# One program instead of three, half-height gate matmuls, an early half of the output projection, and value copies on ScalarE

## The chip, the cores and the metric

The kernel runs on the 8 cores of one Trainium2 chip, one program per core, without any exchange between cores. Each core has five engines with an instruction stream of their own: TensorE (PE; PEld is its weight load), VectorE (DVE), ScalarE (ACT), GpSimd (POOL) and SyncE (SP, which here only issues DMAs). The engines meet through semaphores alone. The metric is the device time of the slowest core in microseconds, and the median of several executions is quoted.

## The reference

One decoder layer on 2048 prompt tokens and on one new token for each of 8 samples. Two branches share one input projection and one output projection.

```python
h = rmsnorm(x, norm_pre_mix); u = h @ w_in                      # 1024 -> 2560
xl, gl, q, k, v = split(u, [512, 512, 512, 512, 512])
# recurrence: causal depthwise conv of 4 taps, then per 64-wide block two gates
xc = conv(xl); xb = xc.reshape(b, s, 8, 64)
r  = sigmoid(einsum('bsni,nij->bsnj', xb, lru_w_a) + b_a)
ig = sigmoid(einsum('bsni,nij->bsnj', xb, lru_w_x) + b_x)
log_a = -8 * r * softplus(-lru_L); a = exp(log_a)
hs = scan(a, sqrt(-expm1(2 * log_a)) * (ig * xc))               # h_t = a_t h_{t-1} + b_t
lru_out = hs * gelu(gl)
# attention: 4 heads, two softmaxes a head (64 wide), values 128 wide
w = softmax(rope(q1) @ rope(k1).T / 8) - lam * softmax(rope(q2) @ rope(k2).T / 8)
att_out = rmsnorm(w @ v) * subln_g * 0.8
x = x + rmsnorm(concat(lru_out, att_out) @ w_out)
x = x + rmsnorm((silu(h2 @ w_gate) * (h2 @ w_up)) @ w_down)     # h2 = rmsnorm(x), 2816 wide
x = x + rmsnorm(sigmoid(x @ ple_gate) * (p @ ple_proj))
```

The new tokens use 512 cached keys and values each, found through a page table, and a stored state of the recurrence. The outputs are the layer's result, the new k and v rows and the final states.

## The kernel before

**Work of a core.** Core c owns 256 prompt tokens and one sample. It computes xl, k and v for all columns up to its own (2050 columns with the sample and padding, features on partitions, in 5 groups of 410 columns), and q, gl and all that follows for its own 258 columns. Every product is done in three matmuls on a high and a low part of both operands: ScalarE writes the high part of a weight block (`split_hi`, L260 and L267), VectorE, or GpSimd for five blocks, the low part (`split_lo`, L273; `split_lo_pool`, L278). `products` (L166) issues the three matmuls.

**Three stages.** `project`, `attend` and `feed` each open a block of their own. A block gives each engine its stream, and at its end all five engines wait for each other before any of them starts the next one: these are the two meeting points inside the program.

**Project.** TensorE goes through 12 jobs a group (4 of xl, 4 of k, 4 of v; 24 matmuls each) with four PSUM banks `acc`. After jobs 2 to 5 it runs a gate step (`gate`, L800): two float32 matmuls of 128x128 by 410 columns, one for each gate, on block-diagonal weights that a memset and four DMAs lay out. ScalarE takes each job out of PSUM (`evacuate`) and, for each gate step, computes two tanh from PSUM (L542, L543), one tanh and one exp (L545, L546). It also squares the next group's x (L507), which GpSimd sums before it splits weights. In group 0 the splits of the kept weights stand between these. After the last group come the own columns of q and gl, and the v jobs of the last group.

**Attend.** A unit is a head and 128 queries; there are 8. In step s TensorE computes the scores of unit s+1 (`scores`, L1182: 12 matmuls for a half of the keys, on 64 rows each, alternating between the two score maps, which lie on different halves of the rows), turns the softmax weights of unit s-1 by 128x128 transposes (L1192) and multiplies by the values (L1213). VectorE adds the mask and takes maxima (`masked`, L1053), combines the two maps (`combine`, L1073), and in steps 0, 3, 5 and 7 copies the turned values out of PSUM (`values_taken`, L1079). ScalarE computes the exponentials (L954), copies the turned weights (L961) and splits the next head's keys (`keys_hi`, L950), whose low part GpSimd makes (L930). The new sample's attention goes in between as steps `sample(0)` to `sample(8)`. At the end the heads are turned back in two pairs (`heads`, L1255), with three matmuls that only keep TensorE busy (`keep_warm`, L173) between them, and split into `mix`.

**Feed.** Output projection (8 jobs of 24 matmuls on `mix`, whose first four of eight blocks are the recurrence and the last four the heads), norms, the feed-forward and the gated input embedding, with a stream of 512 KB weight chunks.

## Time and profile before

| | us |
|---|---|
| median of 3 executions | 790.61 (788.6 to 790.7) |
| the profiled execution | 795.83 |
| its longest span (core 4) | 793.5 |
| longest span of cores 0 to 3 (core 2) | 784.9 |

| engine (core 4) | busy us | share of the span |
|---|---|---|
| PE | 719.3 | 91% |
| DVE | 495.1 | 62% |
| ACT | 389.1 | 49% |
| POOL | 79.9 | 10% |

The difference between span and time of the profiled execution is what lies before the first and behind the last instruction. A busy share is a mean over stages: on core 2 the projection runs from about 20 to 355 us, attention to about 497, and the rest to 784.9.

### The profile page before, as it was taken

To read this page: it belongs to the slowest core of one execution; us is meant where nothing else is said; L and a number is where in the kernel's file an instruction comes from. 1 tells how busy PE (TensorE), PEld (TensorE's weight loads), DVE (VectorE), ACT (ScalarE), POOL (GpSimd) and SP (SyncE) were. 2 spreads that over 40 slices of the span, in tenths; PEclk is the share of its full clock that TensorE was granted. 3 is DMA by queue.
4 is the path that set the end of the run, shared out by engine and by line. 5 is a ranking of instruction groups with operands and counts; after the bars stand their busy time and mean duration, and the time that the engine had idled before them with its cause. 6 is when DMAs were issued, how large, how long until landed. Compare 5 with 4: busy or idle time off the path is not lost. (4 is left out here: it accounts for less than half of the span.)

```text
span 793.5 us, 11299 instructions; the slowest of 8 cores (778.6 to 793.5 us)
## 1 busy us (share of the span) xinstructions
PE 719.3 (91%) x4546; PEld 669.9 (84%) x4546; DVE 495.1 (62%) x711; ACT 389.1 (49%) x582; POOL 79.9 (10%) x44
## 2 busy tenths in 40 slices
PE   3998999999999999795579999897999999999891
PEld 1998989999999999794367689876999999999791
DVE  3889956756756855923745685266556565544653
ACT  5587176166166256223454656443454444544561
POOL 0044111021011000014201100002000000000200
PEclk8899999999999999886667888998999999999996
DMA  8800490550450424599600230250556555565324
GB/s 250 283 3 4 68 210 11 67 125 8 82 114 5 71 43 129 105 186 186 246 12 11 97 133 1 83 170 28 171 180 184 185 183 187 186 186 185 109 80 54
DMA packets 32932, 91.67 MB, mean 116 GB/s; under 512 B 4656, under 2 KB 14128, under 8 KB 31856
## 3 DMA queue, kind: packets, MB, share of 16 engines
q1 hardware_dynamic: 32240, 88.85, 43.0%
q0 software_dynamic: 640, 2.10, 1.0%
q8 instruction: 36, 0.59, 0.3%
q14 instruction: 16, 0.13, 0.1%
HBM read 79.23 MB, written 10.53 MB: 113 GB/s over the span
## 5 line engine op out<-in xcount | busy, mean ns | idle before, releaser
L166 PE MATMUL acc<-normed,weights_kept 128*128 128x410 f32 x960 | 193.5, 361 | 2.0 <-POOL weights_kept L278 2.0
L166 PEld LDWEIGHTS acc<-normed,weights_kept 128*128 128x128 f32 x960 | 183.2, 193 | 9.0 <-issue 5.7
L273 DVE TENSOR_TENSOR weights<-weights_raw,weights 128x1024 fp32r<-128x1024 f32 x92 | 112.4, 1225 | 112.0 <-ACT weights L267 111.4
L166 PE MATMUL own_acc<-normed_own,weights 128*128 128x258 f32 x1248 | 154.0, 286 | 4.5 <-POOL normed_own L1388 3.1
L166 PEld LDWEIGHTS own_acc<-normed_own,weights 128*128 128x128 f32 x1248 | 152.5, 192 | 6.6 <-issue 3.2
L166 PE MATMUL acc<-normed,weights 128*128 128x410 f32 (+1 forms) x672 | 121.9, 343 | 10.7 <-DVE normed L626 6.6
L267 ACT ACTIVATE weights<-weights_raw 128x1024 fp32r<-128x1024 f32 x92 | 96.9, 1056 | 70.3 <-PE own_acc L166 61.4
L166 PEld LDWEIGHTS acc<-normed,weights 128*128 128x128 f32 x672 | 117.5, 198 | 14.0 <-issue 8.5
L166 PE MATMUL own_acc<-feed_forward,weights 128*128 128x258 f32 x528 | 63.4, 282 | 0.0
L166 PEld LDWEIGHTS own_acc<-feed_forward,weights 128*128 128x128 f32 x528 | 63.3, 189 | 0.0
L1053 DVE CUSTOM_DVE_ANT_0 scores<-scores_ps,mask 128x1024 f32<-128x1024 f32 x32 | 37.9, 1220 | 30.1 <-PE scores_ps L1182 21.7
L1182 PE MATMUL scores_ps<-keys_split,queries 64*128 64x512 f32 x192 | 35.5, 516 | 14.7 <-DVE chunk_maxima L1053 12.5
L479 POOL TENSOR_TENSOR squares<-squares 128x1640 f32<-128x1640 f32 (+1 forms) x8 | 24.2, 3026 | 186.4 <-ACT squares L507 186.1
L1182 PEld LDWEIGHTS scores_ps<-keys_split,queries 64*128 64x128 f32 x192 | 23.2, 248 | 23.0 <-issue 10.1
L1213 PEld LDWEIGHTS out_ps<-values,weights_T 128*128 128x128 f32 x256 | 37.3, 231 | 3.5 <-issue 3.1
L633 DVE SCALAR_TENSOR_TENSOR convolved<-xl_behind_its_past,small_constants,convolved 128x410 f32<-128x410 f32 x60 | 38.8, 646 | 2.1
L1213 PE MATMUL out_ps<-values,weights_T 128*128 128x128 f32 x256 | 39.8, 320 | 0.2 <-ACT weights_T L961 0.2
L526 ACT ACTIVATE xl_behind_its_past<-acc 128x410 f32<-128x410 f32 x20 | 10.2, 511 | 57.9 <-PE acc L166 57.9
L954 ACT ACTIVATE scores<-scores,minus_maximum 128x2048 f32<-128x2048 f32 x16 | 32.0, 1999 | 12.0 <-DVE minus_maximum L1061 11.9
L620 DVE SCALAR_TENSOR_TENSOR x<-x,small_constants,rstd 128x410 f32<-128x410 f32 x40 | 22.9, 640 | 21.7 <-ACT rstd L513 21.5
L961 ACT ACTIVATE weights_T<-turned 128x512 f32<-128x512 f32 x32 | 18.1, 598 | 29.1 <-PE turned L1192 29.1
L800 PE MATMUL gates<-convolved,gate_weights 128*128 128x410 f32 x80 | 30.8, 508 | 0.5 <-DVEq L645 0.5
(226 smaller groups left out, 813.7 us busy)
## 6 DMA issues: line engine op xcount, KB each, us to landing
weights_raw<-weights SPq DMA_DIRECT2D x92, 512.0 KB, 4.4
x<-x SPq DMA_DIRECT2D x20, 410.0 KB, 14.2
weights_kept_raw<-weights SPq DMA_DIRECT2D x12, 512.0 KB, 13.5
scratch_vT<-v_columns SPq DMA_DIRECT2D x20, 205.0 KB, 7.1
scratch_kT<-k_columns SPq DMA_DIRECT2D x5, 820.0 KB, 13.3
keys<-scratch_kT SPq DMA_DIRECT2D x3, 1024.0 KB, 7.1
values_T<-scratch_vT SPq DMA_DIRECT2D x3, 1024.0 KB, 6.5
rope_tables<-rope SPq DMA_DIRECT2D x5, 410.0 KB, 14.0
```

What stands on the lines that cost most here:

```text
L166: ins = nc.tensor.matmul(out, lhs(k, a), rhs(k, b), start=first and k == 0 and i == 0, stop=last and k == n - 1 and i == 2)
L267: nc.scalar.activation(kept_slot(n)[:, 0], raw[n % RAWS][:], ACT.Copy).then_inc(w_hi, 1)
L273: nc.vector.tensor_tensor(w[:, 1], whole, w[:, 0].bitcast(F32), ALU.subtract).then_inc(w_lo, 1)
L479: nc.gpsimd.tensor_tensor(a[:, 0:half], a[:, 0:half], a[:, half:2 * half], ALU.add).then_inc(halved, 1)
L620: ins = V.scalar_tensor_tensor(x[g % 2][:, k], x[g % 2][:, k], gain[:, k:k + 1], rstd[:], ALU.mult, ALU.mult)
L633: link(V.scalar_tensor_tensor(y, xpad[:, c, j:j + G], conv_w[:, c, j:j + 1], y, ALU.mult, ALU.add))
L800: ins = T.matmul(gate_ps[n][:, 0:G], gate_w[:, n, c], xc[:, (LC * g + c) % XC], start=True, stop=True)
L954: A.activation(prob[u % 2][:, c], prob[u % 2][:, c], ACT.Exp, bias=nm[:, u % 2, c:c + 1], scale=QSCALE, accum_out=ls[:, u % 2, c:c + 1]).t ...
L961: A.activation(wT[:, part], wt_ps[n % 2][:], ACT.Copy).then_inc(w_taken, 1)
L1053: V.tensor_tensor_reduce(out=prob[u % 2][:, c, k], in0=s_ps[c][:], in1=mask[:, u % TILES, k], scale=1.0, scalar=-BIG, op0=ALU.add, op1=ALU ...
L1182: ins = T.matmul(s_ps[c][:, 512 * n:512 * n + 512], qq[rows, a, h, t * P:t * P + P], kk[rows, b, half * 1024 + 512 * n:half * 1024 + 512 * ...
L1213: ins = T.matmul(o_ps[:], wT[:, part, j * P:j * P + P], vv[:, t], start=t == 0, stop=t == KEYS - 1)
```

## The change

1. The three functions no longer open blocks: each returns five functions, one per engine, and one block calls them in order. Where the meeting point had kept memory apart, single waits stand now: TensorE waits for the last `evacuate` before the first scores, GpSimd for the last projection job before it fetches the cache pages, VectorE for the gating by gl before its first mask, SyncE for `sample_pe` at 8 before it loads the residual, and TensorE for `mixed_ready` before the second part of the output projection. PSUM banks of `attend` are handed to `feed`.
2. The gate weights of the two gates lie in one 128x128 block per LRU chunk, in opposite quadrants. A gate step is two float32 matmuls on 64 rows each. Each gives one half of both gates, so ScalarE takes them in four activations on 64 partitions instead of two on 128. The memset is gone.
3. In `attend` the copy of the turned values is ScalarE's. The splits of the first four output weight blocks are spread over steps 0 to 3 (ScalarE) and 1 to 4 (VectorE), the load of the fourth block stands behind the third head's keys, and the sample steps come one step later.
4. `lru_half(d)`, d = 0 to 3: the recurrence half of four output jobs (12 matmuls each) runs between the two pairs of heads, in place of `keep_warm`; `feed` adds the other half to the same banks.

```diff
+        with nc.Block() as block:
+            @block.sync
+            def _(sp):
+                for stage in stages:
+                    stage[0](sp)
...
 def project(...):
-    gate_w = room("gate_weights", [P, 2, LC, P])
+    gate_w = room("gate_weights", [P, LC, P])
...
-                pool.memset(gate_w[:], 0.0).then_inc(gate_clear, 1)
...
-                    A.activation(hs[:, c], gate_ps[1][:, 0:G], ACT.Tanh, bias=half_b[:, LC + c:LC + c + 1], scale=0.5)
-                    link(A.activation(r_tanh[:], gate_ps[0][:, 0:G], ACT.Tanh, bias=half_b[:, c:c + 1], scale=0.5))
+                for h, (own, other) in enumerate(((slice(0, HD), slice(HD, P)), (slice(HD, P), slice(0, HD)))):
+                    A.activation(hs[own, c], gate_ps[h][other, 0:G], ACT.Tanh, bias=half_b[own, LC + c:LC + c + 1], scale=0.5)
+                    ins = A.activation(r_tanh[own], gate_ps[h][own, 0:G], ACT.Tanh, bias=half_b[own, c:c + 1], scale=0.5)
+                link(ins)
...
-                    for n in range(2):
-                        ins = T.matmul(gate_ps[n][:, 0:G], gate_w[:, n, c], xc[:, (LC * g + c) % XC], start=True, stop=True)
+                for h in range(2):
+                    rows = slice(h * HD, h * HD + HD)
+                    ins = T.matmul(gate_ps[h][:, 0:G], gate_w[rows, c], xc[rows, (LC * g + c) % XC], start=True, stop=True)
...
 def attend(...):
+            pool.wait_ge(job_done, N_KEPT * GROUPS)
...
+            def values_taken(h, part):
+                n = turns["v", h, part]
+                act.wait_ge(t_done, n + 1)
+                wait_if_any(act, pv_done, 4 * (TILES * h - 1) + part + 1)
+                A.activation(vv[:, 4 * part:4 * part + 4], wt_ps[n % 2][:].rearrange("p (t e) -> p t e", t=4), ACT.Copy).then_inc(v_taken, 1)
...
                     exponentials(s, 0)
+                for v in values_at(2 * s):
+                    values_taken(*v)
...
+            def lru_half(d):
+                if d == 0:
+                    pe.wait_ge(max_done, 4 * UNITS)
+                    pe.wait_ge(lru_lo, 1)
+                if d == 2:
+                    pe.wait_ge(w_taken, took["w"])
+                pe.wait_ge(*lo_ready(C_OUT + d))
+                out = (s_ps[0][:, 512:512 + NOWN], s_ps[1][:, 512:512 + NOWN], wt_ps[0][:, 0:NOWN], wt_ps[1][:, 0:NOWN])[d]
+                products(nc, out, LC, blocks(C_OUT + d), lambda k, part: mix[:, k, part], last=False)
...
-                keep_warm(nc, wt_ps[0][:, 0:G], ones[:], rope[:, 0], 3)
+            for d in range(LRU_FIRST):
+                lru_half(d)
                 heads(1)
...
 def feed(...):
+            pe.wait_ge(mix_ready, 2)
                 for d in range(KD):
                     pe.wait_ge(*lo_ready(C_OUT + d))
                     wait_bank(pe, d)
-                    products(nc, bank(d), KD, blocks(C_OUT + d), lambda k, part: mix[:, k, part]).then_inc(feed_done, 1)
+                w, at = blocks(C_OUT + d), LC if d < LRU_FIRST else 0
+                products(nc, bank(d), KD - at, lambda k, part: w(at + k, part), lambda k, part: mix[:, at + k, part], first=at == 0).then_inc(feed_done, 1)
```

ScalarE at the second gate step of group 0, before (`states` takes the input gate, `recurrence_gate` the other one, `weights_kept` is a weight split):

```order
L260 ACTIVATE weights_kept_76<-weights_kept_raw_88 128x1024 [waits weights_kept_in_5]
L526 ACTIVATE xl_behind_its_past<-acc 128x410 [waits projection_done]
L542 ACTIVATE states<-gates,half_gate_bias 128x410 [waits decay_ready,gates_done]
L543 ACTIVATE recurrence_gate<-gates,half_gate_bias 128x410
L545 ACTIVATE quotient<-recurrence_gate,half_softplus_53 128x410 [waits act_chain_project]
L546 ACTIVATE decay<-recurrence_gate,minus_half_softplus_54 128x410
L507 ACTIVATE squares_98<-x_100 128x820 [waits x_in_1_0]
```

The same place now:

```order
L263 ACTIVATE weights_kept_76<-weights_kept_raw_88 128x1024 [waits weights_kept_in_5]
L550 ACTIVATE xl_behind_its_past<-acc 128x410 [waits projection_done]
L567 ACTIVATE states<-gates,half_gate_bias 64x410 [waits decay_ready,gates_done]
L568 ACTIVATE recurrence_gate<-gates,half_gate_bias 64x410
L567 ACTIVATE states<-gates,half_gate_bias 64x410
L568 ACTIVATE recurrence_gate<-gates,half_gate_bias 64x410
L571 ACTIVATE quotient<-recurrence_gate,half_softplus_53 128x410 [waits act_chain_project]
L572 ACTIVATE decay<-recurrence_gate,minus_half_softplus_54 128x410
L531 ACTIVATE squares_98<-x_100 128x820 [waits x_in_1_0]
```

Two activations of the same length in columns have come in ahead of `quotient`, `decay` and the squares.

VectorE in steps 0 and 1 of attention, before, from the maximum of unit 0 on (`scores_112` is unit 1, `weights_70` a split for the output projection):

```order
L1061 TENSOR_SCALAR minus_maximum<-maximum 128x2 [waits dve_chain_attend]
L1079 COPY values<-turned 128x512 [waits turned] x2
L1053 ISA scores_112,chunk_maxima<-scores_ps,mask 128x1024 [waits mask_1_in,scores_done]
L1053 ISA scores_112,chunk_maxima<-scores_ps,mask 128x1024 [waits scores_done]
L1079 COPY values<-turned 128x512 [waits turned] x2
L1053 ISA scores_112,chunk_maxima<-scores_ps,mask 128x1024 [waits scores_done]
L273 TENSOR_TENSOR weights_70<-weights_raw_73,weights_70 128x1024 [waits weights_hi]
L273 TENSOR_TENSOR weights_71<-weights_raw_74,weights_71 128x1024 [waits weights_hi]
L1058 TENSOR_REDUCE maximum<-chunk_maxima 128x2 [waits scores_masked]
```

The same place now:

```order
L1092 TENSOR_SCALAR minus_maximum<-maximum 128x2 [waits dve_chain_attend]
L1084 ISA scores_112,chunk_maxima<-scores_ps,mask 128x1024 [waits mask_1_in,scores_done]
L1084 ISA scores_112,chunk_maxima<-scores_ps,mask 128x1024 [waits scores_done]
L1089 TENSOR_REDUCE maximum<-chunk_maxima 128x2 [waits scores_masked]
L1092 TENSOR_SCALAR minus_maximum<-maximum 128x2 [waits dve_chain_attend]
```

The four copies and the two splits are gone from between the masks of unit 1 and its maximum; ScalarE has the copies behind its exponentials.

TensorE between the two pairs of heads, before and behind the second meeting point:

```order
L1304 MATMUL sample_ps<-sample_out,ones 128x4 [waits sample_dve]
L173 MATMUL turned<-rope_tables,ones 128x410 x3
L1255 MATMUL scores_ps<-identity,heads_out 128x128 [waits heads_scaled,scores_masked]
L900 UNCONDITIONAL_BRANCH
L1591 UNCONDITIONAL_BRANCH [waits barrier_Pool_Activation_PE_DVE_SP_release]
L166 MATMUL own_acc<-mixed,weights_68 128x258 [waits weights_split]
L166 MATMUL own_acc<-mixed,weights_68 128x258 x23
```

The same place now:

```order
L1336 MATMUL sample_ps<-sample_out,ones 128x4 [waits sample_dve]
L167 MATMUL scores_ps<-mixed,weights_68 128x258 [waits weights_split,lru_lo,scores_masked]
L167 MATMUL scores_ps<-mixed,weights_68 128x258 x11
L167 MATMUL scores_ps<-mixed,weights_69 128x258 [waits weights_split]
L167 MATMUL turned<-mixed,weights_70 128x258 [waits weights_split,turned_weights_taken]
L167 MATMUL turned<-mixed,weights_71 128x258 [waits weights_split]
L1286 MATMUL scores_ps<-identity,heads_out 128x128 [waits heads_scaled,scores_masked]
L167 MATMUL scores_ps<-mixed,weights_68 128x258 [waits weights_split,mixed_ready]
```

48 of the 192 matmuls of the output projection stand ahead of the second pair of heads, and the meeting point is a wait on `mixed_ready`.

## Rows read from the trace of the kernel before

**Rows 1.** Spans and granted clock of the cores: span, clock.

```profile
core 2: 784.9 us, clock 0.956
core 4: 793.5 us, clock 0.923
```

**Rows 2.** Busy time by stretch, core 2: length, engines (instructions), PEclk, DMA share, GB/s.

```profile
200.00:300.00 100.00, 100.00 (x507) 94.58 (x506) 65.38 (x97) 43.49 (x65) 7.99 (x4) 1.00 0.35 60
...
600.00:700.00 100.00, 100.00 (x837) 100.00 (x836) 58.15 (x77) 47.72 (x70) 0.00 (x0) 1.00 0.56 185
```

**Rows 3.** TensorE in order of time, core 2, projection: start, length, instruction, count.

```profile
100.53 1.54 PE L800 MATMUL gates<-convolved,gate_weights 128*128 128x410 f32 x4
...
106.41 1.54 PE L800 MATMUL gates<-convolved,gate_weights 128*128 128x410 f32 x4
...
147.32 13.69 PE L166 MATMUL acc<-normed,weights 128*128 128x410 f32 x72
160.85 1.54 PE L800 MATMUL gates<-convolved,gate_weights 128*128 128x410 f32 x4
```

**Rows 4.** TensorE in order of time, core 2, scores of one half.

```profile
440.63 1.66 PE L1182 MATMUL scores_ps<-keys_split,queries 64*128 64x512 f32 x12
442.22 2.05 PE L1213 MATMUL out_ps<-values,weights_T 128*128 128x128 f32 x16
```

**Rows 5.** ScalarE in order of time, core 2, groups 0 and 1, gates and evacuations.

```profile
43.94 0.60 ACT L542 ACTIVATE states<-gates,half_gate_bias 128x410 f32<-128x410 f32 x1 [0.64 <-PE gates L800]
44.44 0.60 ACT L543 ACTIVATE recurrence_gate<-gates,half_gate_bias 128x410 f32<-128x410 f32 x1
...
55.70 0.60 ACT L542 ACTIVATE states<-gates,half_gate_bias 128x410 f32<-128x410 f32 x1 [0.86 <-PE gates L800]
...
60.20 0.51 ACT L530 ACTIVATE k_columns<-acc 128x410 f32<-128x410 f32 x1 [0.98 <-PE acc L166]
...
124.26 0.51 ACT L530 ACTIVATE k_columns<-acc 128x410 f32<-128x410 f32 x1 [1.93 <-PE acc L166]
```

**Rows 6.** GpSimd and TensorE in order of time, core 2, end of group 0.

```profile
72.83 3.48 POOL L278 TENSOR_TENSOR weights_kept<-weights_kept_raw,weights_kept 128x1024 fp32r<-128x1024 f32 x1 [4.87 <-ACT weights_kept L260]
76.36 10.82 PE L166 MATMUL acc<-normed,weights_kept 128*128 128x410 f32 x48 [2.00 <-POOL weights_kept L278]
```

**Rows 7.** Several engines in order of time, core 2, start of attention.

```profile
357.39 2.74 PE L1182 MATMUL scores_ps<-keys_split,queries 64*128 64x512 f32 x12 [1.99 <-PEq L385]
364.78 1.22 DVE L1053 CUSTOM_DVE_ANT_0 scores<-scores_ps,mask 128x1024 f32<-128x1024 f32 x1 [9.42 <-DMA mask<-mask]
384.71 1.06 ACT L950 ACTIVATE keys_split<-keys 128x1024 fp32r<-128x1024 f32 x1 [8.43 <-DMA keys<-scratch_kT]
385.85 2.37 POOL L930 TENSOR_TENSOR keys_split<-keys,keys_split 128x1024 fp32r<-128x1024 f32 x1 [17.85 <-ACT keys_split L950]
388.37 2.93 PE L1182 MATMUL scores_ps<-keys_split,queries 64*128 64x512 f32 x12 [2.72 <-DVE chunk_maxima L1053]
388.73 2.36 DVE L273 TENSOR_TENSOR weights<-weights_raw,weights 128x1024 fp32r<-128x1024 f32 x2 [0.50 <-ACT weights L267]
399.13 2.93 PE L1182 MATMUL scores_ps<-keys_split,queries 64*128 64x512 f32 x12
```

**Rows 8.** Who waited for whom, TensorE, 398 to 478 us: total, times, longest.

```profile
PE sample_ps L1222 <- ACT pages_k_T L974: 4.8, 3, 2.3
```

**Rows 9.** Groups, core 2: exponentials and copies of turned weights.

```profile
L954 ACT ACTIVATE scores<-scores,minus_maximum 128x2048 f32<-128x2048 f32 x16 | 32.0, 2002 | 17.5 <-DVE minus_maximum L1061 17.4
...
L961 ACT ACTIVATE weights_T<-turned 128x512 f32<-128x512 f32 x32 | 17.6, 594 | 24.8 <-PE turned L1192 24.8
```

**Rows 10.** TensorE and VectorE in order of time, core 2, end of attention.

```profile
492.72 2.31 PE L173 MATMUL turned<-rope_tables,ones 128*128 128x410 f32 x6
496.71 0.75 DVE L1127 SCALAR_TENSOR_TENSOR mixed<-scores_ps,head_gain,mixed 128x512 fp32r<-128x512 f32 x1 [0.41 <-ACT mixed L992]
497.77 24.81 PE L166 MATMUL own_acc<-mixed,weights 128*128 128x258 f32 x192 [2.14 <-PEq L900]
```

More of the change, by code:

```diff
@@ L87 @@
 RAWS = 3
+LRU_FIRST = 4
 XC = 4
@@ new lines, in feed_sync @@
+        def feed_sync(sp):
+            sp.wait_ge(s_pe, 8)
+            sp.dma_start(xr[:], io["x"][LAST, :, :, OWN_AT:]).then_inc(x_in, 16)
+            for n in range(C_OUT + SLOTS + RAWS, N_CHUNKS):
+                if n == C_OUT + SLOTS + 8:
+                    sp.dma_start(p_raw[:], io["p"]).then_inc(p_in, 16)
+                load_chunk(sp, n)
+            for n, span in enumerate(SPANS):
+                sp.wait_ge(y_ready, n + 1)
+                sp.dma_start(io["y"][:, :, span], z[:, :, span]).then_inc(y_out, 16)
+            sp.wait_ge(y_out, 32)
```

2041 lines of the change are left out of this document (1013 added, 1028 removed).

## The prediction

> **What bounds the kernel now.** I read the spans of the cores first. The longest, 793.5 us, is core 4's at a granted clock of 0.923, while core 2 needs 784.9 at 0.956 with the same program [rows 1]; I take rows from core 2, since core 4 is lengthened by its clock and not by its order. The busy time by stretch comes next. From 200 to 300 TensorE is busy for 100 of 100 us while ScalarE is busy for 43.5 and VectorE for 65.4, and from 600 to 700 it is 100 again [rows 2]: in the projection and the feed-forward only TensorE's time counts, and the other engines only where they make it wait. Three places are not like that, and I look there in order of time. At the end of group 0 TensorE stands 2.00 us for a weight split of GpSimd, which itself stood 4.87 us for ScalarE [rows 6]. At the start of attention the first mask stands 9.42 us for its DMA, and the keys of the second head are there only at 384.71 [rows 7]. Between attention and the output projection TensorE stands 2.14 us [rows 10].
>
> The sum is made against the profiled execution, 795.83 us (span 793.5 and 2.3 around it). It lies 5.2 above the median 790.61, which is nearer to core 2's span plus 2.3, or 787.2; the change of time is carried over to the median.
>
> **Gate steps on TensorE.** Gate step to gate step is 106.41 - 100.53 = 5.88 us, and a job without one (160.85 - 147.32) / 3 = 4.51 [rows 3]. A gate step costs 1.37. Its two matmuls leave four records, so each matmul is two passes of 1.37 / 4 = 0.342.
>
> The scores show matmuls of 64 rows on different halves side by side: 12 of 512 columns go from 440.63 to 442.22, 1.59 us [rows 4]. At 2.4 GHz and a column a cycle one takes 0.213; twelve in a row would be 2.56, six pairs 1.28. So they pair, and 0.31 is left for going into and out of the 64-row form. But there the halves alternate. A gate step now issues both passes of the upper half, then both of the lower. If they start in program order, only the second and the third pass lie side by side: 3 x 0.342 + 0.31 = 1.34, or 0.03 less than now. Over 16 steps of groups 1 to 4 (group 0 ends on a wait, below) that is -0.5 us. Bounds: all passes paired, 0.68 + 0.31 = 0.99 and 16 x -0.38 = -6.1; none paired, 1.37 + 0.31 = 1.68 and +5.0. I take -0.5, the value that the order of the passes gives.
>
> The Trainium skill (TensorE: Matmul & The Clock Gate, Part 3, The mechanism) says that matmuls start and end strictly in program order. By that rule it is -0.5; no row here shows it for matmuls of two passes.
>
> **Gate steps on ScalarE.** Two tanh start 0.50 us apart, 43.94 to 44.44 [rows 5], at the same 410 columns; half the partitions shorten nothing that a row would show. Two more cost +1.0 a gate step. In groups 1 to 4 this lies in idle time: ScalarE is busy for 43.5 of 100 us [rows 2], and behind the fourth gate step of group 1 it still stands idle for 1.93 [rows 5], so 0. Without that cover the price would be up to 2.0 - 1.93, next to nothing.
>
> Group 0 has the weight splits in the same stream. Walking it: +1.0 for the first step, -0.64 idle before the second, +1.0, +1.0 for the third, -0.86 idle before the fourth, +1.0, and -0.98 idle before the evacuation [rows 5] make +1.5. Behind it come the next norm and the split that GpSimd waits for, and TensorE waits for GpSimd [rows 6]. The whole 1.5 shows there: +1.5. Bounds: 0, if the norm has slack that I don't see, and +4.0 without any idle time.
>
> **First meeting point.** TensorE waits 1.99 us at it [rows 7], but the mask arrives only at 364.78, 7.4 us behind the scores' start: 0. GpSimd's page fetches start some 2 us earlier and share the DMA engines with the mask; I leave that at 0, too, between -1.3 (a core where the mask is early) and +1.
>
> **Attention.** What counts is the arrival of the second head's keys at 384.71. From there 1.06 on ScalarE, GpSimd until 388.22, scores until 391.30, two masks of 1.22 until 393.7 [rows 7], and the other half's scores can start. They start at 399.13: VectorE came late out of unit 0 and 1, because it had waited for turned values to copy, and then made two splits of 2.36 ahead of the maximum that everything else hangs on, and a sample step lay before the scores. All three are gone from there: -5.4. Given back is what has only moved: the first sample steps now lie in later steps, where TensorE waits 4.8 / 3 = 1.6 us for each copy by ScalarE [rows 8] and spends 0.6 on the transposes, so +2.2. The copies cost ScalarE 16 x 0.59 us [rows 9], the splits VectorE one in each of four steps; both engines have idle time there (17.4 and 24.8 us of ScalarE's before these two groups alone [rows 9]), so 0. Attention: -3.2. Bounds: -5.4, if nothing is given back; +1.7, if the four splits of 1.23 stand in the chain from mask to maximum.
>
> **End of attention.** The early halves are 48 matmuls. A feed-forward matmul of 258 columns takes 100 / 837 = 0.1195 us [rows 2], so 5.74. They take the place of 2.28 us of warming matmuls [rows 10], and the second pair of heads, ready at once today, comes 5.74 - 2.28 = 3.46 later. Behind it 5.74 us of work are gone: -2.3. The last split ends at 496.71 + 0.75 = 497.46 and the projection starts at 497.77 [rows 10]; without the meeting point I leave 0.1 of these 0.31: -0.2. Bounds: 192 x 0.1195 = 22.9, but the projection took 24.81 [rows 10], so 1.9 went to a clock at its lower level. Without that fall -4.4; with the halves wholly at 1.2 GHz they take 11.5 and the term is +3.3. I take -2.5. SyncE's residual load comes earlier and nobody waits for it.
>
> **Sum.** -0.5 + 1.5 + 0 - 3.2 - 2.5 = -4.7 us. The profiled 795.83 would be 791.1, the median 790.61 becomes 785.9.
>
> **The rivals.**
> - *The gate passes pair fully.* For it: the scores pair without loss. Against it: the passes of a half stand together in the stream. 5.6 better than the forecast: 780.3.
> - The Trainium skill (TensorEngine Tiling (Array Packing), Overview, Theoretical Speedup) promises up to twice the speed where the contraction is 64 or less. By that rule the gate steps end at 780.3; the scores bear it out for single passes.
> - *They don't pair.* For it: no row shows two-pass matmuls on 64 rows. Then 0.31 is pure loss, 5.5 worse than the forecast: 791.4, no change.
> - *ScalarE becomes what attention waits for; this is the slower side.* TensorE's next turns wait until the turned values are copied, and the copies now stand behind an exponential of 2.0 us [rows 9]. That decides wherever the maximum comes later than the turned values, in steps 3, 5 and 7, each with two such places: up to 6 x 2.0 = 12.0 and 797.9; from three places on the change is slower or no better. Against it: VectorE's maxima come earlier now.
> - *The early halves run at the lower clock.* TensorE did so at the start of the projection. 5.8 worse than the forecast: 791.7, no change.
> - That the change does not do what it says: the meeting points are gone, but only 1.99 and 0.3 us stood at them, and the first is covered by the mask. This is in the forecast.
>
> **How the numbers follow.** Forecast 0.47 (own range 782.5 to 789.3), full pairing 0.20, no pairing 0.12, ScalarE 0.13, low clock 0.08. A measurement tells 0.3%, 2.4 us, from no change: faster is below 788.2, slower above 793.0. Faster: nearly all of the forecast (0.41), the full pairing (0.20), a little of the others: 0.62. Same: the rest of the forecast and most of the two cases near 791.5: 0.20. Slower: 0.18, mostly ScalarE. The range goes from 778.5 (full pairing and nothing given back in attention) to 793.0, which leaves out part of the ScalarE case and of the unpaired one.
>
> **What would show it.** Gate step to gate step 5.85 us against 5.88 (5.5 and 6.2 for the two rivals). ScalarE 3.6 us from first tanh to the end of the exp, and TensorE's wait for GpSimd near 78 instead of 76.4. The second half's scores of unit 2 some 9 us behind the keys' arrival instead of 14.4. Between the pairs of heads 5.7 us of projection matmuls, and 17 to 19 us of it behind. The prediction is wrong if TensorE in attention waits for value copies by more than a few us in total, or if the keys arrive later than 30 us behind the projection's end.

## The result

The changed kernel takes 779.21 us (median; 778.56 to 780.0), the one before 790.65 beside it. The ratio is 0.9856, 95% interval 0.9834 to 0.9878: 11.4 us faster. The forecast was 785.9, 4.7 us faster. The time lies 0.7 us inside the edge of the range (778.5 to 793.0) and the direction was right, but the gain is 2.4 times the one forecast, so the prediction was wrong in size. Measured again later (last part of the experiments), the ratio was 0.9859. All times and ratios here are of executions in which the two dies ran alike; in some others, of either kernel, the cores of a die show a lower granted clock and take some per cent longer, as in the profiled one of the kernel before (795.83).

The profiled execution took 778.56. This view gives span and granted clock of the cores, beside [rows 1]:

```profile
core 2: 774.1 us, clock 0.960
...
core 6: 776.5 us, clock 0.961
```

**The projection.** TensorE in order of time on core 2, group 1, beside [rows 3]:

```profile
107.51 0.96 PE L825 MATMUL gates<-convolved,gate_weights 64*128 64x410 f32 x4
...
113.11 0.96 PE L825 MATMUL gates<-convolved,gate_weights 64*128 64x410 f32 x4
...
120.80 0.99 PE L825 MATMUL gates<-convolved,gate_weights 64*128 64x410 f32 x4 [2.03 <-ACTq L570]
```

Gate step to gate step is 113.11 - 107.51 = 5.60 us against 5.88, so the pairs save 0.28 in each step, 4.5 over 16 steps. But the third interval is 7.69: TensorE stands 2.03 us for ScalarE (L570 is ScalarE's signal that it has read the gate banks). This is the longest such wait of group 1: over the eight cores its third interval is 5.63 to 7.69 in this trace and 5.62 to 6.80 in the second trace of the changed kernel. ScalarE in the same place:

```profile
106.40 0.73 ACT L571 ACTIVATE quotient<-recurrence_gate,half_softplus 128x410 f32<-128x410 f32 x1
...
113.24 1.83 ACT L531 ACTIVATE squares<-x 128x820 f32<-128x820 f32 x2 [0.82 <-DMA x<-x]
115.23 0.89 ACT L531 ACTIVATE squares<-x 128x820 f32<-128x820 f32 x1 [0.15 <-DMA x<-x]
116.73 0.89 ACT L531 ACTIVATE squares<-x 128x820 f32<-128x820 f32 x1 [0.61 <-DMA x<-x]
117.65 0.51 ACT L554 ACTIVATE k_columns<-acc 128x410 f32<-128x410 f32 x1
118.19 0.60 ACT L567 ACTIVATE states<-gates,half_gate_bias 64x410 f32<-64x410 f32 x1
118.80 0.60 ACT L568 ACTIVATE recurrence_gate<-gates,half_gate_bias 64x410 f32<-64x410 f32 x1
119.41 0.59 ACT L567 ACTIVATE states<-gates,half_gate_bias 64x410 f32<-64x410 f32 x1
120.02 0.60 ACT L568 ACTIVATE recurrence_gate<-gates,half_gate_bias 64x410 f32<-64x410 f32 x1
```

The squares of the next group wait for x from DRAM in ScalarE's stream, and four tanh stand behind them where two stood before. In group 0 the fourth gate step waits for ScalarE on every core: its interval is 7.4 us in both traces, 5.88 in the kernel before. TensorE's wait for GpSimd's split comes later, as forecast, and another 0.90 us of it follows at 83.69. Core 2 again:

```profile
55.20 0.96 PE L825 MATMUL gates<-convolved,gate_weights 64*128 64x410 f32 x4 [1.72 <-ACTq L570]
...
74.46 3.49 POOL L281 TENSOR_TENSOR weights_kept<-weights_kept_raw,weights_kept 128x1024 fp32r<-128x1024 f32 x1 [3.51 <-ACT weights_kept L263]
78.00 4.78 PE L167 MATMUL acc<-normed,weights_kept 128*128 128x410 f32 x24 [1.39 <-POOL weights_kept L281]
```

From the first gate step of group 0 to the first of group 1 it takes 65.8 us against 64.0 (means of eight cores).

**Attention.** The keys of the second head, the maximum of unit 1, and TensorE's scores behind them, core 2, in order of time, beside [rows 7]:

```profile
383.27 1.06 ACT L975 ACTIVATE keys_split<-keys 128x1024 fp32r<-128x1024 f32 x1 [3.92 <-DMA keys<-scratch_kT]
384.40 0.17 DVE L1092 TENSOR_SCALAR minus_maximum<-maximum 128x2 f32<-128x2 f32 x1
386.83 2.08 PE L1202 MATMUL scores_ps<-keys_split,queries 64*128 64x512 f32 x12 [4.04 <-POOL keys_split L955]
391.68 1.66 PE L1202 MATMUL scores_ps<-keys_split,queries 64*128 64x512 f32 x12 [0.87 <-POOL keys_split L955]
```

From the keys' arrival to the second half's scores it is 391.68 - 383.27 = 8.41 us against 14.4; on most cores it is 9.0. What TensorE waits for most from the keys' arrival to the first heads, core 2 (total, times, longest), beside [rows 8]:

```profile
PE sample_ps L1242 <- ACT pages_k_T L1005: 5.4, 3, 2.3
PE scores_ps L1202 <- POOL keys_split L955: 4.9, 2, 4.0
PE sample_ps L1247 <- ACT pages_k_T L1005: 1.7, 1, 1.7
```

No wait for a value copy is in this list, and from 395 us to the heads no core waits for a maximum; core 2 of the kernel before (second trace, from 400 us on) waited for one twice, 1.4 us in all.

**End of attention.** TensorE in order of time, core 2, beside [rows 10]:

```profile
482.30 0.60 PE L1286 MATMUL scores_ps<-identity,heads_out 128*128 128x128 f32 x4
...
482.88 3.12 PE L167 MATMUL scores_ps<-mixed,weights 128*128 128x258 f32 x24
485.84 3.04 PE L167 MATMUL turned<-mixed,weights 128*128 128x258 f32 x24
488.72 0.60 PE L1286 MATMUL scores_ps<-identity,heads_out 128*128 128x128 f32 x4
490.89 3.15 PE L167 MATMUL scores_ps<-mixed,weights 128*128 128x258 f32 x24 [1.56 <-DVE mixed L1152]
493.88 3.07 PE L167 MATMUL turned<-mixed,weights 128*128 128x258 f32 x24
496.79 11.73 PE L167 MATMUL scores_ps<-mixed,weights 128*128 128x258 f32 x96
509.22 0.70 PE L1626 MATMUL out_ps<-squares_own_summed,ones 128*128 128x258 f32 x2 [0.70 <-DVEq L1551]
```

The halves fill 5.84 us between the two pairs of heads, and 17.63 us of projection follow. From 482.30 to the projection's end at 508.52 it is 26.2 us.

### The profile page after: what moved, and what is told of

Its sections match the earlier page's. It is cut to its first block, busy times and chain, and to the rows that moved or that the text cites. A ratio compares the mean times of both kernels' runs of the same rounds, so it can differ in the third digit from the quotient of the medians.

```text
span 776.5 us, 11307 instructions; the slowest of 8 cores (762.3 to 776.5 us)
## 1 busy us (share of the span) xinstructions
PE 696.6 (90%) x4540; PEld 642.7 (83%) x4540; DVE 479.8 (62%) x695; ACT 422.9 (54%) x638; POOL 77.9 (10%) x43
## 3 DMA queue, kind: packets, MB, share of 16 engines
q1 hardware_dynamic: 32240, 88.85, 43.5%
## 4 chain that ended last, share of the span: by engine, by line
PE 61%; DVE 15%; DMA 10%; ACT 8%; issue 2%; SPq 2%; POOL 1%; POOLq 0%; ACTq 0%; DVEq 0%
PE acc L167 20%; PE scores_ps L167 19%; PE turned L167 10%; DMA x<-x 6%; PE out_ps L1233 4%; DMA keys<-scratch_kT 3%; PE scores_ps L1202 3%; PE turned L1212 2%; DVE states L689 2%; DVE x L645 1%; DVE weights L276 1%; PE gates L825 1%; DVE normed L651 1%; DMA weights_raw<-weights 1%; ACT recurrence_gate L568 1%
## 5 line engine op out<-in xcount | busy, mean ns | idle before, releaser
L167 PEld LDWEIGHTS acc<-normed,weights_kept 128*128 128x128 f32 x960 | 178.1, 189 | 15.5 <-issue 5.6
L167 PE MATMUL acc<-normed,weights_kept 128*128 128x410 f32 x960 | 187.0, 353 | 3.3 <-POOL weights_kept L281 3.1
L276 DVE TENSOR_TENSOR weights<-weights_raw,weights 128x1024 fp32r<-128x1024 f32 x92 | 112.5, 1225 | 105.4 <-ACT weights L270 104.4
L167 PE MATMUL scores_ps<-normed_own,weights 128*128 128x258 f32 x768 | 93.2, 282 | 0.0
L167 PEld LDWEIGHTS scores_ps<-normed_own,weights 128*128 128x128 f32 x768 | 92.5, 189 | 0.0
L167 PE MATMUL turned<-normed_own,weights 128*128 128x258 f32 x480 | 60.6, 283 | 5.1 <-POOL normed_own L1419 3.1
L167 PEld LDWEIGHTS turned<-normed_own,weights 128*128 128x128 f32 x480 | 58.4, 189 | 7.2 <-issue 3.3
L167 PE MATMUL scores_ps<-feed_forward,weights 128*128 128x258 f32 x396 | 47.8, 282 | 0.0
L167 PEld LDWEIGHTS scores_ps<-feed_forward,weights 128*128 128x128 f32 x396 | 47.6, 189 | 0.0
L1233 PEld LDWEIGHTS out_ps<-values,weights_T 128*128 128x128 f32 x256 | 33.7, 212 | 3.4 <-issue 2.9
L1233 PE MATMUL out_ps<-values,weights_T 128*128 128x128 f32 x256 | 36.1, 299 | 0.2 <-ACT weights_T L986 0.2
```

Source lines behind the costliest of these rows:

```text
L167: ins = nc.tensor.matmul(out, lhs(k, a), rhs(k, b), start=first and k == 0 and i == 0, stop=last and k == n - 1 and i == 2)
L276: nc.vector.tensor_tensor(w[:, 1], whole, w[:, 0].bitcast(F32), ALU.subtract).then_inc(w_lo, 1)
L1233: ins = T.matmul(o_ps, wT[:, part, j * P:j * P + P], vv[:, t], start=t == 0, stop=t == KEYS - 1)
```

## The experiments

Each is the changed kernel with one edit (shown in short, not as the whole code), timed beside the kernel before on the same chip. A ratio is to that; the changed kernel itself stands at 0.9856 and 0.9859. Since the last landing of a store and the keys' arrival move single executions by several us, each run is also read by two stretches, as a mean over its eight cores: from the start of ScalarE's first split of the second head's keys to the first transpose of heads ("keys to heads"), and from there to the end of the output projection.

### What the gate pairs are worth

```
-  4 x Tanh on 64 partitions, 2 matmuls of 64 rows
+  2 x Tanh on 128 partitions, 2 matmuls of 128 rows
```

> The changed kernel with the gate steps as they were (128-row matmuls, two tanh of 128 partitions); all else of the change stays. Theory A, from the trace of after: the pairs shorten a gate step from 5.88 to 5.60 us, which over 16 steps of groups 1 to 4 is 4.5 us; ScalarE's two more tanh give back 1.3 in group 0 and about 2 in group 1, where TensorE waits 2.03 for the bank at the fourth gate step. Undoing them costs 4.5 - 3.3 = +1.2 us: about 780.4. Theory B, the prediction's: the pairs are worth 0.5 on TensorE and cost 1.5 on ScalarE, so undoing them saves 1.0: about 778.2. Theory C: the fall of the clock behind the waits is paid on the slowest core, so the pairs cost more than they bring: 776 to 777.

Measured: 780.0, ratio 0.9884 (0.9862 to 0.9906), 0.27% above the changed kernel, or 2.1 us; the two intervals together leave some 2.5 either way, so the time alone excludes the prediction's theory B (1.0 less) but not that the pairs are worth nothing. The traces say more. From the first gate step to the last it takes 262.5 us on the mean here (262.3 to 262.7 over the cores), and 261.7 and 260.6 in the two traces of the changed kernel: the pairs are worth 0.9 and 1.9 us up to there, and 0.28 in the last step. They lose 1.8 in group 0 and win 2.9 and 3.1 from group 2 on; in group 1 it is +0.2 and -0.7, as ScalarE's wait for x is longer or shorter. Theory A holds; the prediction's (the pairs cost 1.0) falls.

```
-  if j == 3: square(g + 1)      (ScalarE; the norm at j == 6)
+  if j == 4: square(g + 1)      (from group 1 on; the norm at j == 7)
```

> The changed kernel; from group 1 on ScalarE squares the next group's rows behind the third gate step and not ahead of it, and the norm follows one job later. Theory A: in group 1 the squares wait for x from DRAM (to 116.7 us in the trace) and hold up the tanh behind them, and that is where TensorE's 2.03 us at the fourth gate step come from; the wait goes, and with it the fall of the clock on the cores that have one: 2 to 3.5 us less, 776 to 777. Rival: the tanh alone fill ScalarE there, the wait stays or moves to the norm one job later: 779 to 781.

Measured: 776.27, ratio 0.9835 (0.9811 to 0.9858), and attention's first scores at 353.5. TensorE in order of time, core 2 of this kernel, the same steps of group 1:

```profile
108.14 0.96 PE L826 MATMUL gates<-convolved,gate_weights 64*128 64x410 f32 x4
...
113.73 0.96 PE L826 MATMUL gates<-convolved,gate_weights 64*128 64x410 f32 x4
...
119.33 0.96 PE L826 MATMUL gates<-convolved,gate_weights 64*128 64x410 f32 x4
```

Both intervals are 5.60 now; the wait of 2.03 is gone. The edit moves the squares' wait for x and their own 3.2 us away together. Which of the two it was is seen in group 3 of the changed kernel, core 2, where the squares stand in the same place without a wait:

```profile
234.25 3.21 ACT L531 ACTIVATE squares<-x 128x820 f32<-128x820 f32 x4
```

The gate step behind them comes in time, 240.66 - 235.03 = 5.63. So the squares' wait for x was the cause in group 1. Group 0, which the edit leaves as it was, keeps its 7.4. The gain of 0.22% (1.7 us) is less than the intervals leave open; from the first gate step to the last the traces show 260.1 against 261.7 and 260.6.

### The early halves and the two meeting points

```
-  for d in range(4): lru_half(d)
+  keep_warm(..., 3)             (the projection whole, behind the heads)
```

> The changed kernel without the early halves of the output projection; three warming matmuls stand there again, and the whole projection follows behind the second pair of heads. Theory A, the prediction's: the 48 matmuls take 5.74 us, delay the second pair of heads by 3.46 and save 5.74 behind it, so undoing them costs 2.3 us: about 781.5; if a fall of the clock comes back at the projection's start, up to 1.9 more: 783.4. Rival: the gain at the end of attention came from the meeting point that is gone, not from the halves: 779 to 780.

Measured: 779.6, ratio 0.9887 (0.9866 to 0.9908): 0.30% or 2.4 us above the changed kernel, at the edge of what the intervals tell. From the first heads to the projection's end it takes 28.97 us against 26.23; the norm behind starts 0.55 us after the projection against 1.0 to 1.1, so net 2.2. The prediction's price is right. The granted clock fell at the projection's start on one core of eight only (core 7, 0.72 in the first 6 us), where the projection takes 24.9 us and not 23.4.

```
+  for part in (stages[:2], stages[2:]): with nc.Block() ...     (second meeting)
+  for part in (stages[:1], stages[1:]): with nc.Block() ...     (first meeting, the other kernel)
```

> The changed kernel with the second meeting point back: all engines meet between attention and the output projection's second part. Theory A: TensorE waits 1.56 us there now for the last split of VectorE; the meeting adds some 0.6 to reach the 2.14 of before, and the lower clock behind it up to 1.9: 779.8 to 781.7. Rival: the loads for the residual and the next weights, which SyncE and ScalarE could start ahead of the meeting, start later, and the feed-forward's first products wait for them: over 783.

Measured: 777.42, ratio 0.9856 (0.9824 to 0.9888), no difference in time; heads to projection's end 27.02 against 26.23, and the norm 0.76 behind it against 1.0 to 1.1: 0.5 us net. Each core starts the second part 0.4 us later; on cores 4 and 5 the clock fell there, too (0.72), and it takes 19.1 us where the others need 17.6. These are the two parts of theory A, which had more for either.

> The changed kernel with the first meeting point back, all engines meet between projection and attention. Theory A, the prediction's: the mask and the second head's keys arrive when they arrive, so nothing changes: within 1 of 779.2. Theory B: the meeting's 1.99 us against the 0.7 to 1.1 that TensorE waits now show in full on cores where the mask is early: +1.3 or 780.5. Theory C: the meeting holds back the page fetches, which then no longer compete with the keys, and the time falls by 1 to 2.

Measured: 775.01, ratio 0.9846 (0.982 to 0.9872), no difference, which speaks against theory B. The second head's keys arrive at 375.7 on the mean, where the changed kernel has 380.4 and 377.5; that theory C is behind it is not settled by this run.

### Which part of attention's order carries the gain

Three groups of instructions moved. Each was put back alone, then in pairs, then all.

```
copies:  -  ScalarE, behind the exponentials: values_taken(*v)    +  VectorE, between the masks
splits:  -  one in each of steps 0 to 3 (1 to 4)                  +  four ahead of the second maximum,
                                                                     fourth chunk loaded earlier
sample:  -  steps 2 and 3                                         +  one step earlier
```

> The changed kernel with the copies of turned values on VectorE again, between its masks; splits and sample steps stay where the change put them. Theory A: the copies are what held VectorE at the start of attention (it waited 2.93 and 3.62 us for turns with masks queued behind) and what made the 1.43 us of waits of TensorE for maxima later; from the arrival of the second head's keys to the end of attention it takes 3 to 5 us more than the 101 of the changed kernel: 782 to 784. Theory B, the prediction's: only the stretch up to the next scores hangs on them, and ScalarE gets 9.5 us back: +1 to +2, 780 to 781. Rival C: ScalarE was the wait in the changed kernel, so it gets faster: 777.

> The changed kernel with the four weight splits for the output projection ahead of attention's first and second maximum again (ScalarE and VectorE), and the fourth chunk's load in its old place. Theory A: two splits of 2.36 us in sum stand on VectorE ahead of the second maximum, and ScalarE's behind the keys; from the keys' arrival to the next half's scores it takes 2.4 us more than the 8.4 of the changed kernel: 781.5. Rival: one split in each of four steps stands in the chain from mask to maximum (1.22 us in the trace) and that is worse: 4 x 1.2 - 2.4 = 2.4 less, 777. Rival: the earlier load of the chunk delays the keys: their arrival goes back by 1 to 2 us and the time with it, 782 to 783.

> The changed kernel with the sample's steps one step earlier again, as they were. Theory A, the prediction's: moving them gave back 2.2 us, as TensorE now waits 1.3 to 2.3 for each copy of pages behind the keys; undone, the time falls by 2: 777. Theory B: the steps cost the same in either place, and early they stand partly where TensorE waits for keys anyway: 0 to -1. Rival: at their old place a wait for the pages' DMA holds TensorE ahead of the scores: +1 to +2.

> The changed kernel with the whole order of attention as it was: copies on VectorE, splits and the fourth chunk early, sample steps early. Gate pairs, early halves and the missing meeting points stay. Theory A: attention's order carries the change; from the arrival of the second head's keys to the first pair of heads it took 108.7 us on the mean of four cores before and 100.6 on the mean of eight after, so the time rises by some 8 and little is left of the gain: 785 to 787, ratio to before 0.995. Rival: the two undone alone gave +4 and +6, and if they only add up it is 789, no gain at all. Rival, the prediction's: attention is worth 3.2, the time rises by 3: 782, ratio 0.990.

The copies cost 0.5%, some 4 us, as their theory A had it; the splits 0.8%, some 6 us, more than any of their theories; the sample 0.1%, which the intervals do not tell from nothing, and not the 2 us less of theory A. All three cost 1.0%, as theory A of that run had it, where the single ones add up to 1.4%. So the pairs were run too.

> The changed kernel with copies and splits at their old places, the sample steps at their new ones. Theory A, one cover: either of the two put back alone loses nearly all of it, so both cost no more than all three put back: ratio to before 0.994 to 0.996, from the keys' arrival to the first heads 106 to 107 us. Theory B, they add up (0.5% and 0.8%): 0.9988, 111 to 112 us, and the early sample steps give 0.3% back in the old order.

> The changed kernel with copies and sample steps at their old places; of attention only the splits are moved. Theory A: as with the copies alone back, 0.991, 105 to 106 us from keys to heads. Theory B, additive with the sample's small part (0.1%): 0.9918, the same within the interval. Rival C: the copies cost only where the sample steps lie late, so this is as fast as the changed kernel: 0.986.

> The changed kernel with splits and sample steps at their old places; of attention only the copies are moved. Theory A and B: as with the splits alone back, 0.993 to 0.995, 107 us from keys to heads. Rival C: early sample steps fill the time that the splits leave TensorE waiting, so it is faster than with the splits alone: 0.989 to 0.991.

> The kernel before, for a trace of eight undisturbed cores: from the keys' arrival to the first heads 107 to 109 us as on the four cores at hand, 2.9 us more from the first heads to the projection's end than the changed kernel, and a granted clock of 0.88 to 0.91 from 300 to 500 us against 0.91 to 0.93.

| put back | ratio (95%) | median us | keys to heads, us |
|---|---|---|---|
| nothing (two traces) | 0.9856, 0.9859 | 779.2, 775.9 | 100.6, 100.4 |
| sample | 0.9869 (0.9834 to 0.9905) | 776.3 | 100.1 |
| copies | 0.9908 (0.9876 to 0.9940) | 780.2 | 106.1 |
| splits | 0.9936 (0.9908 to 0.9965) | 780.7 | 107.2 |
| copies, sample | 0.9895 (0.9867 to 0.9923) | 783.3 | 108.2 |
| splits, sample | 0.9913 (0.9888 to 0.9938) | 784.2 | 105.4 |
| copies, splits | 0.9933 (0.9908 to 0.9958) | 786.2 | 110.0 |
| all three | 0.9962 (0.9944 to 0.9979) | 783.5 | 106.6 |
| the kernel before (one execution) | 1 | 790.3 | 108.3 |

The runs are from several chips, so the ratios are what compares. The stretches are one execution each; the nine traces with the new order of attention lie between 100.2 and 102.2, so that differences of 2 us tell little there.

All three put back cost 1.03%, 8.1 us: by time, attention's order carries some 70% of the change; by the stretch it is 6.1 us.

How copies and splits share this is not settled; each ratio leaves some 0.3% open either way. With the sample's steps late, as in the changed kernel, either alone already loses most of it: 0.50% and 0.78%, both together 0.75%, and in the stretch 5.6, 6.7 and 9.5 us, not 12.3. That looks like one cover, under which TensorE is only freed when neither stands on VectorE ahead of what it waits for. It is theory A in time, though its 106 to 107 us for the pair was too little, and 110.0 is nearer to B's 111 to 112. With the sample's steps early, as in the kernel before, the two cost 0.26% and 0.44% alone and 0.93% together: in time more together than singly, while the stretch has 8.0, 5.2 and 6.4 us, less together. Of the two other pairs' theories, C falls for copies and sample (0.986); for splits and sample 0.9913 lies between C and the others.

The sample's place by itself neither costs nor brings anything that the time tells. The early sample makes the stretch 1.8 and 3.4 us shorter with the splits early (107.2 to 105.4, 110.0 to 106.6) but 2.1 longer with the copies alone back (106.1 to 108.2), so no single price for it comes out.

The two cost in different places. With the splits back it takes 12.8 us from the keys to the second half's scores (mean), 9.0 in the changed kernel and 9.6 with the copies back; from those scores to the heads it takes 96.5 us with the copies back, 94.3 with the splits, 91.6 with neither.

How the splits do it is seen in the kernel with them early. VectorE, ScalarE, GpSimd and TensorE in order of time, core 3:

```profile
380.14 1.06 ACT L974 ACTIVATE keys_split<-keys 128x1024 fp32r<-128x1024 f32 x1 [4.21 <-DMA keys<-scratch_kT]
...
385.12 2.36 DVE L276 TENSOR_TENSOR weights<-weights_raw,weights 128x1024 fp32r<-128x1024 f32 x2 [3.93 <-ACT weights L270]
...
387.06 2.62 POOL L954 TENSOR_TENSOR keys_split<-keys,keys_split 128x1024 fp32r<-128x1024 f32 x1 [3.44 <-ACT keys_split L974]
...
387.58 2.12 DVE L1094 TENSOR_SCALAR minus_maximum<-maximum 128x2 f32<-128x2 f32 x1
...
389.74 2.00 ACT L978 ACTIVATE scores<-scores,minus_maximum 128x2048 f32<-128x2048 f32 x1 [2.76 <-DVE minus_maximum L1094]
...
391.40 1.97 PE L1217 MATMUL turned<-identity,softmax_difference 128*128 128x128 f32 x8 [4.80 <-DVE softmax_difference L1106]
394.01 2.93 PE L1207 MATMUL scores_ps<-keys_split,queries 64*128 64x512 f32 x12 [0.65 <-DVE chunk_maxima L1086]
```

VectorE's last mask is over at 381.19, but its splits wait until 385.12 for ScalarE, which does them behind the keys. The maximum follows at 387.40, its negative stands 2.12 us instead of 0.17, and TensorE waits 4.80 for the weights behind it: 13.9 us from the keys to the second half's scores, 9.0 without. The copies cost later: in the kernel with copies on VectorE, TensorE waits for maxima again, late in attention. Core 0, TensorE:

```profile
448.26 1.68 PE L1200 MATMUL scores_ps<-keys_split,queries 64*128 64x512 f32 x12 [0.66 <-DVE chunk_maxima L1074]
...
454.18 1.67 PE L1200 MATMUL scores_ps<-keys_split,queries 64*128 64x512 f32 x12 [0.57 <-DVE chunk_maxima L1074]
...
459.56 1.67 PE L1200 MATMUL scores_ps<-keys_split,queries 64*128 64x512 f32 x12 [0.86 <-DVE chunk_maxima L1074]
```

These make 2.1 of its 5.6 us, on every core. The granted clock bears part of the rest. Busy time from 300 to 500 us on core 2 (columns as in [rows 2]), first the kernel before, from its second trace:

```profile
300.00:500.00 200.00, 158.20 (x1067) 137.71 (x1066) 120.96 (x203) 96.38 (x150) 25.01 (x15) 0.88 0.44 110
```

and the changed one:

```profile
300.00:500.00 200.00, 165.53 (x1183) 146.34 (x1184) 114.68 (x192) 112.03 (x182) 24.73 (x15) 0.93 0.46 119
```

On the mean of eight cores it is 0.879 before, 0.917 after and 0.906 with the copies on VectorE. At two levels of 1.2 and 2.4 GHz, 0.879 means that 24% of the 200 us ran at the lower one, 48 us, and 0.917 means 33. But this window holds other work in each kernel, the wait for the keys and, in the changed one, 18 us of output projection. From the keys to the heads alone it is 0.894 before, 0.924 after and 0.909 with the copies back: 23 us at the lower level before, 15 after. Half speed loses at most half of that difference, so the clock's part is at most 4 us of the 7.8 between these two stretches. What each single wait cost in clock was not separated.

### A faster version

> The changed kernel, with GpSimd fetching the sample's value pages behind the splits of the second head's keys and no longer ahead of attention. Theory A: the second head's keys take 26 us from issue to landing because mask, pages, stores and two chunks share the DMA engines (over 95% busy from 332 to 380 us); 1 MB less ahead of them brings the keys 2 to 4 us earlier and the time with them where the keys are what attention waits for: 776 to 778. Rival: the keys wait for the store of the last keys and their own queue, so the pages don't matter: 779. Rival: GpSimd's four fetches now stand ahead of the third head's key splits: 780.

Measured: 773.28, ratio 0.9847 (0.9822 to 0.9871) beside 0.9859 for the changed kernel on the same chip: no difference that can be told in time. The keys arrive at 375.7 on the mean against 377.5, a little less than theory A's 2 to 4 us, and at 376.9 on the latest core against 380.4.

```
+  squares and norm as in the second experiment
-  value pages ahead of attention          +  behind the key splits of the second head (GpSimd)
-  second and third chunk ahead of it      +  behind the second head's values (SyncE)
```

> The changed kernel with three edits: the squares behind the third gate step from group 1 on, the value pages behind the second head's keys, and the output projection's second and third chunk loaded behind the second head's values. Theory A: 2 to 3 from the squares, and another 2 to 6 from keys that come earlier by 2 MB less traffic, until the masks of the first head are what attention waits for: 771 to 775. Rival: the chunks then come late for the splits in attention's second step, ScalarE stands for them, and half of it is lost: 776 to 778.

> The changed kernel once more, as the base for the three others on the same chip: ratio to before 0.9856 as in the first measurement, within 0.003, if the chip and the hour make no difference; the keys of the second head land between 375 and 385 us.

Measured: 770.07 against 775.92 for the changed kernel beside it, ratio 0.9783 (0.9761 to 0.9804) against 0.9859 (0.9833 to 0.9884): 0.76%, some 6 us faster again, and 16.5 below the kernel before on that chip (786.54). That is just beyond theory A, and the rival falls. The keys' arrival on the slowest core of each, ScalarE in order of time, first the faster version (core 3):

```profile
372.70 1.06 ACT L977 ACTIVATE keys_split<-keys 128x1024 fp32r<-128x1024 f32 x1 [4.20 <-DMA keys<-scratch_kT]
```

and the changed kernel beside it (core 7):

```profile
379.65 1.06 ACT L975 ACTIVATE keys_split<-keys 128x1024 fp32r<-128x1024 f32 x1 [6.14 <-DMA keys<-scratch_kT]
```

On the mean 371.7 against 377.5, with 100.2 and 100.4 us from keys to heads: 5.8 of the gain is the arrival of the keys, and the first scores start only 0.9 earlier. The keys' load is issued 0.9 earlier and takes 17.2 us until the split where it took 22.1; with the squares' edit alone (second experiment) it takes 22.5. So here the traffic beside and ahead of the keys, more than the projection, sets when the second head begins.

## Why the prediction was wrong, point by point

- **Gate passes on TensorE: the step failed.** Forecast was 5.85 us from step to step, since only the second and third of four passes would lie side by side; it is 5.60. TensorE on core 2, from two windows of 0.01 us inside one gate step of the changed kernel:

```profile
101.91 0.61 PE L825 MATMUL gates<-convolved,gate_weights 64*128 64x410 f32 x2
...
102.36 0.51 PE L825 MATMUL gates<-convolved,gate_weights 64*128 64x410 f32 x2
```

  Two passes run together, then the other two: all four pair. -4.5 us instead of -0.5; the rival "full pairing" (5.5, -6.1) came nearest. By the rule of strict program order, from the Trainium skill (TensorE: Matmul & The Clock Gate, Part 3, The mechanism), it was 5.85, and the trace does not agree with what I made of it: I took the two passes of a matmul as standing together, which no row shows.
- By the page TensorEngine Tiling (Array Packing), Overview, Theoretical Speedup, of the Trainium skill it was up to twice the speed; the trace agrees in part, with 0.28 of 0.68 us.
- **Gates on ScalarE: half missed.** Group 0's +1.5 came as +1.8 up to group 1, with TensorE's wait for GpSimd's split at 78.00 against 76.36; that the fourth gate step itself would wait for ScalarE, 1.72 us, was not forecast. In groups 1 to 4 I put 0, with 43.5% of ScalarE busy as the cover; but in group 1 the stream waits for x from DRAM just ahead of the third gate step's tanh, and the fourth gate step stands up to 2.03. A busy share over 100 us, read in a later group, hid that, and the idle 1.93 I added lies behind the fourth step, not ahead of it. The half tanh also start 0.61 us apart, not 0.50, so a gate step costs 1.34 more (106.40 - 103.84 = 2.56 against 103.77 - 102.55 = 1.22 from the first tanh to the quotient) where I had 1.0. The whole of the gates was +1.0 and is -1.1 to -2.2 (traces) or -2.1 (time).
- **First meeting point: 0, right.** With it back the time is the same.
- **Attention: the term was mis-sized, -3.2 for -6 to -8.** Its first half is right: 9.0 us from the keys to the second half's scores, as forecast, on the mean of both traces. The step that failed is the other half: +2.2 for the rest of attention, from the sample's steps, with copies and splits put at 0 there since both engines had room for them. From the second half's scores to the heads it takes 91.6 us (means of eight cores), against 93.6 in the kernel before and 91.8 with the whole old order put back: -2.0 or 0 where I had +2.2. The sample's price was not the error. With its steps early the second half's scores come 1.2 us later, and the rest takes 89.9, 1.7 less, near the 2.2 (nine traces with late steps: 91.4 to 93.0). What was wrong is the 0: put back alone, the copies make the rest 4.9 us longer and the splits 2.7. I had counted their removal from VectorE only up to the second half's scores. How much of this is each one's own is open, as the pairs did not add up.
- **End of attention: right.** -2.5 forecast; 2.2 from the halves and 0.5 from the meeting. 5.84 us between the pairs and 17.6 behind, as it said. The 1.9 us that I read as a fall of the clock at the projection's start belong to few cores: in either trace of the kernel before it is two of eight (24.8 us against 23.4), in the changed kernel none.
- The rival on the slower side, ScalarE as attention's wait, did not come: no wait for a value copy is in the changed kernel's list. That the maxima come earlier is the likely reason, but no run singles it out.
- Sum of what was measured: -1.1 to -2.2, 0, -6 to -8, -2.2 and -0.5 make -9.8 to -12.9, where the time moved by -11.4. Gates were short by 2 to 3 us and attention by 3 to 5, and these two make the miss. Nothing of it lies behind: from the norm behind the projection to VectorE's last instruction it takes 255.1 and 255.8 us on the mean in the two traces of the kernel before, 255.3 and 255.1 in those of the changed one.
- The range's lower end was added up wrongly, as full pairing with nothing given back is 780.3 - 2.2 = 778.1 and not 778.5; the measured time lies above both.

## What to carry to other kernels

An instruction taken out of an in-order stream can be worth what waits behind it in every step of the loop, not only at the one stall where the profile shows it longest. What two such instructions cost need not add up, and it can hang on where a third one stands, so put them back singly and together before a price is given to either. A busy share says nothing of a cover where the stream also waits for a transfer: look at the rows just behind the added work. And where a stage starts with a transfer, ask what else is on the DMA engines beside it before shortening the stage itself.

## What the runs showed of the hardware that was not expected

- Four tanh of 64 partitions start 0.61 us apart, two of 128 partitions 0.50, at the same 410 columns.
- Some of VectorE's instructions stand while GpSimd runs a split with two inputs. Two weight splits take 4.52 us where GpSimd's key split begins during the first of them, and 2.36 where it begins during the second (above, 385.12, with GpSimd at 387.06). The second trace of the kernel before, core 2, VectorE and GpSimd:

```profile
390.95 4.52 DVE L273 TENSOR_TENSOR weights<-weights_raw,weights 128x1024 fp32r<-128x1024 f32 x2
...
391.46 2.93 POOL L930 TENSOR_TENSOR keys_split<-keys,keys_split 128x1024 fp32r<-128x1024 f32 x1 [2.45 <-ACT keys_split L950]
```

  The two-column negative of the maximum stood 2.12 us in the same way (387.58 above, to the end of GpSimd's split). The masks, which read PSUM, do not stand; the changed kernel, core 2:

```profile
389.25 2.38 POOL L955 TENSOR_TENSOR keys_split<-keys,keys_split 128x1024 fp32r<-128x1024 f32 x1 [2.47 <-ACT keys_split L975]
...
390.10 1.22 DVE L1084 CUSTOM_DVE_ANT_0 scores<-scores_ps,mask 128x1024 f32<-128x1024 f32 x1
```

  The first two agree with the Trainium skill (SBUF — State Buffer, Terms), by which the two engines share a port pair that one of them holds for a whole instruction.
- From VectorE's last instruction to the end of the span it takes 5.0 to 8.9 us, another figure on each core of one execution (774.1 - 765.88 = 8.2 on core 2, 776.5 - 770.81 = 5.7 on core 6 of the changed kernel), and up to 12.5 in other runs. Only the last store is under way then, so part of the scatter of single executions is its landing.
